# The opening of a decoder layer: x in four loads, small vectors ahead of the modulation blocks, sums of squares on TensorE, early dummy instructions

### What does this kernel compute?

```python
def rmsnorm(x, g):
    y = x * lax.rsqrt(jnp.mean(x * x, axis=-1, keepdims=True) + 1e-6)
    return y * g

def short_conv_mixer(h, w_in, w_conv, w_out):
    b_gate, c_gate, xh = jnp.split(h @ w_in, 3, axis=-1)
    return (b_gate * causal_dwconv(c_gate * xh, w_conv)) @ w_out

def conv_ffn(h, w_up, w_conv, w_down):
    u, g = jnp.split(h @ w_up, 2, axis=-1)
    return (jax.nn.silu(causal_dwconv(u, w_conv)) * g) @ w_down

cond = jax.nn.silu(c)
sh1, sc1, gt1, sh2, sc2, gt2 = split(cond @ ada_w + ada_b, 6)
h = rmsnorm(x, ln_mix_g) * (1.0 + sc1) + sh1
x = x + gt1 * short_conv_mixer(h, sc_in, sc_conv, sc_out)
h = rmsnorm(x, ln_ffn_g) * (1.0 + sc2) + sh2
x = x + gt2 * conv_ffn(h, ffn_up, ffn_conv, ffn_down)
```

### Which lines change?

x is loaded in four pieces of two chunks each, in place of two. The small vectors (`cols`) are loaded right behind x, ahead of the first two `ada` blocks. Each pair of squared chunks is summed on TensorE (four groups of columns for a chunk, accumulated over 8 chunks in PSUM), in place of four additions on VectorE and one summing pass on TensorE; the warm-up products are divided anew, with 9, 8 and 13 in place of 14, 9 and 8. ScalarE applies Silu to c between the second and the third pair of squares. It runs a Silu on one column before all else, and GpSimd a power on one column. ScalarE copies rstd before it makes the first `w_hi`, and VectorE reads that copy for the first chunk too, not PSUM; VectorE takes the mean after silu(c) is there, and makes the first `w_lo` after the normalised chunks 0 and 1.

```diff
@@ sync
             sp.dma_start(c_row, c_in).then_inc(c_loaded, 16)
-            for i in range(2):
-                ks = slice(i * NK // 2, (i + 1) * NK // 2)
+            for i in range(NK // 2):
+                ks = slice(2 * i, 2 * i + 2)
                 sp.dma_start(x[:, ks, :], x_in[:, ks, :]).then_inc(x_loaded[i], 16)
+            sp.dma_start(cols[:], cols_in).then_inc(const_loaded, 16)
...
-                if k == 0:
-                    sp.dma_start(cols[:], cols_in).then_inc(const_loaded, 16)
@@ gpsimd
-            pool.memset(minus_half[:], -0.5)
+            pool.memset(minus_half[:], -0.5).then_inc(half_made, 1)
+            pool.wait_ge(half_made, 1)
+            pool.tensor_tensor(pow_warm[:], minus_half[:, 0:1], minus_half[:, 0:1], ALU.mult).then_inc(half_made, 1)
+            pool.wait_ge(half_made, 2)
+            pool.tensor_tensor(pow_warm[:], pow_warm[:], minus_half[:, 0:1], ALU.pow).then_inc(half_made, 1)
             pool.memset(ones[:], 1.0).then_inc(consts_made, 1)
@@ scalar
-                act.wait_ge(x_loaded[i // 2], 16)
+                act.wait_ge(x_loaded[i], 16)
...
-                if stage == 0:
-                    act.wait_ge(xr_made, 1)
-                else:
-                    act.wait_ge(rstd_spread, 2)
+                act.wait_ge(rstd_spread, stage + 1)
...
-            for i in range(NK // 2):
+            act.wait_ge(half_made, 1)
+            act.activation(act_warm[:], minus_half[:, 0:1], ACT.Silu)
+            for i in range(NK // 4):
                 square_pair(i)
             act.wait_ge(c_spread, 1)
             act.activation(cond[:].rearrange("p (b n) -> p b n", b=2), ps[:, 0:2, :], ACT.Silu).then_inc(cond_made, 1)
-            split(0)
+            for i in range(NK // 4, NK // 2):
+                square_pair(i)
             act.wait_ge(bias_made, 1)
             for k in range(NK):
                 make_scale(0, k)
-                if k > 0 and k not in RAW_UNITS:
+                if k == 0:
+                    copy_rstd(0)
+                if k not in RAW_UNITS:
                     split(k)
                 make_shift(0, k)
-                if k == 0:
-                    copy_rstd(0)
                 make_first_h(k)
                 make_first_h_hi(k)
@@ vector
-            def add_pair(i):
...
             def make_xr(k):
-                dve.wait_ge(rstd_spread if k == 0 else rstd_copied, 1)
-                dve.tensor_tensor(h_in(k), x[:, k, :], ps[:, RSTD, 0:N1] if k == 0 else rstd[:], ALU.mult).then_inc(xr_made, 1)
+                dve.wait_ge(rstd_copied, 1)
+                dve.tensor_tensor(h_in(k), x[:, k, :], rstd[:], ALU.mult).then_inc(xr_made, 1)
...
-            for i in range(1, NK // 2 + 1):
-                add_pair(i)
             dve.wait_ge(const_loaded, 16)
-            take_mean(0)
...
             dve.wait_ge(cond_made, 1)
+            take_mean(0)
             for k in range(NK):
                 add_up(2 * k)
                 add_up(2 * k + 1)
                 if k == 0:
-                    split(0)
                     make_xr(0)
                 if k + 1 < NK:
                     make_xr(k + 1)
-                if k > 0 and k not in RAW_UNITS:
+                if k not in RAW_UNITS:
                     split(k)
@@ tensor
+            def sum_pair(i):
+                pe.wait_ge(pair_squared, i + 1)
+                for k in (2 * i, 2 * i + 1):
+                    sum_squares(0, x_squares(i)[:, k % 2 * N1:(k % 2 + 1) * N1], k == 0, k == NK - 1)
...
-            warm_up(14)
-            pe.wait_ge(squares_added, NK // 2)
-            sum_squares(0, 0, True, True)
+            sum_pair(0)
+            sum_pair(1)
             warm_up(9)
+            sum_pair(2)
+            sum_pair(3)
+            warm_up(8)
             spread_rstd(0)
-            warm_up(8)
+            warm_up(13)
             pe.wait_ge(cond_made, 1)
```

More of the change, by code:

```diff
@@ L215, in build_program @@
         minus_half = sb("minus_half", [P, 4])
+        pow_warm = sb("pow_warm", [P, 1])
+        act_warm = sb("act_warm", [P, 1])
         ident = sb("ident", [P, P])
@@ L278, in build_program @@
         const_loaded, c_loaded = sem("const_loaded"), sem("c_loaded")
-        x_loaded = [sem(f"x_loaded{i}") for i in range(2)]
+        x_loaded = [sem(f"x_loaded{i}") for i in range(NK // 2)]
         raw_loaded = [sem(f"raw_loaded{i}") for i in range(RAW)]
@@ L285, in build_program @@
         w_lo_made = sem("w_lo_made")
+        half_made = sem("half_made")
         consts_made, bias_made, cond_made = sem("consts_made"), sem("bias_made"), sem("cond_made")
-        c_spread, squares_added = sem("c_spread"), sem("squares_added")
+        c_spread = sem("c_spread")
         ada_done, scale_made, gate_made = sem("ada_done"), sem("scale_made"), sem("gate_made")
@@ L410, in square @@
                 if d >= SQ_RING:
-                    act.wait_ge(summed, 1 + d - SQ_RING + 1)
+                    act.wait_ge(summed, NK + d - SQ_RING + 1)
                 act.activation(sq[:, d % SQ_RING, 0:N2], x[:, d, HALO:N1], ACT.Square).then_inc(squared, 1)
@@ L608, in make_gate @@
                                   ALU.add).then_inc(gate_made, 1)
-            def add_pair(i):
[L612 to L620, removed]
             def take_mean(stage):
                 groups, size = groups_of(stage)
-                dve.wait_ge(summed, 1 if stage == 0 else 1 + NK)
+                dve.wait_ge(summed, (stage + 1) * NK)
                 dve.tensor_scalar(mean_sq[0:size, 0:groups], ps[0:size, SUMS:SUMS + groups, 0:1].rearrange("p g n -> p (g n)"),
@@ L887, in first_product, with sum_squares @@
                     op.then_inc(w_used, 1)
-            def sum_squares(stage, slot, first, last):
+            def sum_squares(stage, squares, first, last):
                 groups, size = groups_of(stage)
                 for g in range(groups):
-                    op = pe.matmul(ps[0:size, SUMS + g, 0:1], sq[:, slot, g * size:(g + 1) * size], ones[:, 0:1],
+                    op = pe.matmul(ps[0:size, SUMS + g, 0:1], squares[:, g * size:(g + 1) * size], ones[:, 0:1],
                                    start=first, stop=last)
                 op.then_inc(summed, 1)
+            def sum_pair(i):
+                pe.wait_ge(pair_squared, i + 1)
+                for k in (2 * i, 2 * i + 1):
+                    sum_squares(0, x_squares(i)[:, k % 2 * N1:(k % 2 + 1) * N1], k == 0, k == NK - 1)
             def sum_chunk(d):
                 pe.wait_ge(squared, d + 1)
-                sum_squares(1, d % SQ_RING, d == 0, d == NK - 1)
+                sum_squares(1, sq[:, d % SQ_RING, 0:N2], d == 0, d == NK - 1)
             def spread_rstd(stage):
```

### Where does the old version spend its time?

One profiled execution on the slowest core, in us unless ns is written; L12 is line 12 of the kernel. 1 busy time (PEld: TensorE's weight loads), 2 busy tenths in 40 slices (PEclk: granted clock), 3 DMA queues, 4 the chain that ended last, 5 costly groups with the idle time before them and its releaser, 6 DMA issues.

```text
span 321.1 us, 7024 instructions; the slowest of 8 cores (319.6 to 321.1 us)
## 1 busy us (share of the span) xinstructions
PE 303.3 (94%) x2440; PEld 294.8 (92%) x2440; DVE 242.5 (76%) x410; ACT 167.0 (52%) x296; POOL 3.9 (1%) x10
## 2 busy tenths in 40 slices
PE   6977679999999999989999999999999999999996
PEld 3877578899999999989999999999999999999996
DVE  0689993889997999899779999977877774445510
ACT  0555545464436477767486866646465563333300
POOL 1200000000000000100000000000000000000000
PEclk9999999999999999999999999999999999999999
DMA  5999999999999999996538688877586657755000
GB/s 142 317 320 339 333 324 322 318 312 319 336 322 339 314 320 333 336 311 193 200 129 263 249 253 251 298 232 246 185 282 189 203 186 235 230 184 132 29 25 17
DMA packets 22645, 79.20 MB, mean 247 GB/s; under 512 B 2513, under 2 KB 3665, under 8 KB 22610
## 3 DMA queue, kind: packets, MB, share of 16 engines
q1 hardware_dynamic: 22610, 78.75, 76.0%
HBM read 77.69 MB, written 1.05 MB: 245 GB/s over the span
## 4 chain that ended last, share of the span: by engine, by line
PE 67%; DVE 9%; DMA 9%; issue 7%; ACT 6%; SPq 2%; DVEq 0%; ACTq 0%
PE ps L867 21%; PE ps L871 20%; PE ps L870 20%; DMA raw<-weights 6%; PE ps L879 6%; DVE ada L601 4%; DMA cols_sb<-cols 3%; ACT w_hi L419 2%; DVE w_lo L663 2%; SPq L364 1%; DVE h_lo L656 1%; ACT h_hi L456 1%; ACT shift L444 1%; DVE h L646 1%; ACT sq L451 1%
## 5 line engine op out<-in xcount | busy, mean ns | idle before, releaser
L867 PE MATMUL ps<-h_hi,w_hi 128*128 128x258 f32 (+2 forms) x448 | 127.3, 284 | 9.2 <-DVE h_lo L637 8.0
L870 PE MATMUL ps<-h_lo,w_hi 128*128 128x258 f32 (+2 forms) x448 | 125.8, 281 | 0.0
L871 PE MATMUL ps<-h_hi,w_lo 128*128 128x258 f32 (+2 forms) x448 | 125.6, 280 | 0.0
L419 ACT ACTIVATE w_hi<-raw 128x1024 fp32r<-128x1024 f32 x92 | 96.4, 1052 | 33.9 <-PE ps L867 25.6
L663 DVE TENSOR_TENSOR w_lo<-raw,w_hi 128x1024 fp32r<-128x1024 f32 x92 | 111.0, 1217 | 2.7 <-ACT w_hi L419 2.4
L867 PEld LDWEIGHTS ps<-h_hi,w_hi 128*128 128x128 f32 x448 | 84.2, 188 | 11.5 <-issue 11.4
L871 PEld LDWEIGHTS ps<-h_hi,w_lo 128*128 128x128 f32 x448 | 84.5, 189 | 0.0
L870 PEld LDWEIGHTS ps<-h_lo,w_hi 128*128 128x128 f32 x448 | 84.1, 188 | 0.1
L867 PE MATMUL ps<-mid_hi,w_hi 128*128 128x256 f32 (+2 forms) x288 | 81.0, 281 | 0.9 <-DVE mid_lo L707 0.9
L871 PE MATMUL ps<-mid_hi,w_lo 128*128 128x256 f32 (+2 forms) x288 | 80.2, 278 | 0.0
L870 PE MATMUL ps<-mid_lo,w_hi 128*128 128x256 f32 (+2 forms) x288 | 80.2, 278 | 0.0
(11 more groups left out here) (82 smaller groups left out, 207.6 us busy)
## 6 DMA issues: line engine op xcount, KB each, us to landing
raw<-weights SPq DMA_DIRECT2D x98, 512.0 KB, 6.5
ada<-ada_t SPq DMA_DIRECT2D x48, 512.0 KB, 14.4
x<-x_t SPq DMA_DIRECT2D x2, 520.0 KB, 6.9
out_t<-work SPq DMA_DIRECT2D x8, 128.0 KB, 3.5
cols_sb<-cols SPq DMA_DIRECT2D x1, 77.5 KB, 9.7
work<-c_row SPq DMA_DIRECT2D x1, 4.0 KB
```

Source lines behind the costliest of these rows:

```text
L419: act.activation(w_hi[:, n % SPLIT, :], raw[:, n % RAW, :], ACT.Copy).then_inc(w_hi_made, 1)
L867: first = pe.matmul(out_cols, hi, v_hi, start=start, stop=False)
L870: pe.matmul(out_cols, hi, v_lo, start=False, stop=False)
L871: op = pe.matmul(out_cols, lo, v_hi, start=False, stop=stop)
```

### How fast was the old version?

| | before |
|---|---|
| times of two runs | 322.91 and 357.93 us (median 340.42) |
| profiled execution, its own time | 322.64 us |
| its span, slowest core | 321.1 us (cores: 319.6 to 321.1) |
| granted TensorE clock, by core | 0.989 to 1.000 of full speed |
| TensorE matmul busy | 303.3 us, 94% of the span |
| VectorE busy | 242.5 us, 76% |
| ScalarE busy | 167.0 us, 52% |
| DMA | 79.20 MB, mean 247 GB/s |
| chain that ended last | TensorE 67%, VectorE 9%, DMA 9%, issue 7%, ScalarE 6% |

### What did the forecast say?

TensorE is nearly always busy after the first 20 us, so only an earlier first product helps: 1.7 us gained, DMA leaving 1.0 or less, 0.8 kept, 322.9 to 322.1 us, range 320.0 to 324.0.

### Did it help?

Run time went up by 1.1%.

The change makes the kernel slower: the ratio of the new time to the old is 1.0112, with a 95% interval of 1.0082 to 1.0143. That is about 3.6 us on 323. The lowest runs are 326.51 us after and 322.75 us before; the profiled execution took 327.12 us against 322.64.

A forecast was written before the change was run, and what follows sets the result against it.

The forecast's parts named there:

- rstd copied at about 14.5 us: Head, norm strand: squares earlier, four VectorE additions gone, cols some 3 us sooner, power warm, so rstd is copied about 14.5 us.
- the first weight block would bound the head: Head, weight strand: the first weight block still lands at 15.06 us, with the norm off this path.
- first product at 18.4: Head: from 15.06, split 1.06, shift 0.4, h 0.7, h_hi 0.5, h_lo and hand-over 0.6; first product 1.7 us earlier.
- a change over 2% out of reach: Whole run: over 2% needs 6.5 us, about a third of the head; faster 0.015, within 2% 0.965, slower 0.02.
- strongest way to a slower run: First steps: idle TensorE and fewer warm-ups drop the clock; a few steps at half speed cost about 4 us, 327 us.
- DMA would cap what a faster head gives: First stage: sixth weight block lands about 38.8, split at 39.76; slack 1.0 us shrinks the 1.7 us head start.

### Why was the prediction wrong?

**The main cause.** Moving the sums of squares from four VectorE additions to TensorE, with products of ones in line amid them and behind them, made TensorE the slowest strand of the head. Before, 8 records summed the squares in 0.60 us. Now 64 do: 7.2 us at the slow rate. Products of ones stand amid them (4.19 us) and between them and the spread (3.76 us), all in one order, so that work that should fill waits became work that is waited for. With the sums and the old division of the products of ones put back and all the rest of the change kept, the first h_lo came at 18.8 to 20.1 us and the time was that of the kernel before (ratio 0.9985, interval 0.9906 to 1.0065; cores at full clock 319.7 to 321.0 us). With only the sums moved in the kernel before, and the products of ones divided as in the changed one, it took 329.09 us, with h_lo at 24.6 to 27.6 us. The larger part of the loss lies in the products of ones: with the sums left on TensorE and only the 9 and the 8 products of ones taken out, the power started at 14.53 us and not at 18.48, and the median core at full clock took 320.9 us, 1.2 us more than with the kernel before on the same chip. How their part divides between the nine and the eight was not tried.

**The step that failed.** The prediction had rstd copied at about 14.5 us; it was copied at 23.38 on the slowest core and at 19.52 on the fastest. It counted what leaves VectorE (four additions) and gave no time to what enters TensorE. The price could be read from the trace of the kernel before: 8 records in 0.60 us at the fast rate, times eight, is 4.8 us, and 18 records of ones, 2.25 us, stand among them. From 6.9 us on, when TensorE is free, this alone puts the mean at 14 us and, with the power and the spread behind it, the copy of rstd past 17, even at the fast rate. The forecast that the first weight block would bound the head fell with it; ScalarE never waited for that block. It did not hold without the sums on TensorE either: with them put back, rstd was copied at 16.14 us on core 3 and the first w_hi made behind it at 16.42, so that h_lo came at 18.96 us, where the prediction's times would put it at about 17.8 (first product at 18.4, less 0.6 for h_lo and the hand-over). The change had put that copy ahead of w_hi.

The prediction called a change over 2% out of reach, as it would need 6.5 us. The time did stay within 2% (1.12%), but not for that reason: the head of the slowest core alone moved by 6.66 us, and 2.2 us of that did not reach the end.

**Where 6.7 us of the head went.** From core 5 before to core 0 after, the first h_lo moved from 19.55 to 26.21 us, by 6.66 us. The start of the power moved from 14.06 to 18.48, by 4.42 us: sums and nine products of ones. The gap from there to the spread went from 2.30 to 2.99 us, 0.69 us, because eight products of ones outlast the power (1.91 us). The spread itself took 1.81 us and not 1.08, 0.73 us. From its end to h_lo 2.93 us passed and not 2.11, 0.82 us, since the first w_hi is now made after rstd is copied and not while it is awaited.

**The slow rate.** The prediction's strongest way to a slower run had the clock fall in the first steps of the products, at 327 us and with a small chance. That its time was nearly right is luck: the steps did not run slow (on core 0 the rate had risen by about 26 us, ahead of the first product), and the slow rate was that of the head before them. On core 0 TensorE ran at the slow rate through the whole head, 0.233 us for a record of the products of ones, where the 18 behind the sum had 0.125 before; on cores 2 and 4 the rate rose at about 13 to 14 us, their h_lo came at 22.57 and 22.35 us, and they ended at 321.7 and 321.6 us, 3.9 and 4.0 us before core 0. The Trainium skill, in TensorE: Matmul & The Clock Gate, "Part 1: The HAM clock gate", says that "the default state is throttled, and activity releases the throttle"; the traces agree in that each core began slow and rose under work (0.233 and 0.125 us for a record of ones), but on core 0 TensorE was busy without a gap from 6.91 us and rose only at about 26. The amount of work weighs more for the run as a whole. With the 9 and the 8 products of ones taken out, all of the sums ran at the slow rate and the power still started at 14.53 us on every core, and full-clock cores took 320.7 to 322.0 us. With the nine moved ahead of the sums, the rate rose early on four cores (321.7 to 322.6 us) and not on the other four (325.1 to 325.4 us), and the run took 326.94 us.

**Why an earlier head brings nothing either.** The prediction said that DMA would cap what a faster head gives. This was right in kind. From the first h_lo to the end, all eight cores of the changed kernel took 299.1 to 299.4 us, whether h_lo came at 22.35 or at 26.22 us: there each microsecond of the head is one of the run. (The 13 products of ones behind the spread cost nothing that shows: they held the first product on core 0 until 27.57 us, and on core 4 nothing waited for them.) The cores of the kernel before, with h_lo at 18.4 to 19.7 us, took 300.5 to 301.8 us for the same rest, so an early head loses 1 to 2.6 us again. In the chain of waits from 60 to 150 us, weight and modulation blocks in flight hold 19.7% on core 5 before, and 30.8% (20.2% and 10.6%) on the core that ended at 319.7 us with the sums put back; on cores 0 and 4 of the changed kernel they are not among its lines. Such a share alone is no lost time: without the 9 and the 8 products of ones it was 31.2% on core 4, at 320.9 us, and this core took 299.4 us from h_lo on. What is lost shows in TensorE's busy time. The table of stretches (length; busy time with records of PE, PEld, DVE, ACT and POOL; granted clock; DMA share; GB/s), first core 5 before:

```profile
46.00:60.00 14.00, 13.25 (x69) 11.60 (x70) 8.63 (x17) 7.94 (x19) 0.00 (x0) 1.00 1.00 321
...
140.00:160.00 20.00, 18.67 (x153) 18.12 (x152) 17.36 (x43) 13.30 (x29) 0.00 (x0) 1.00 0.69 223
```

Then core 0 after:

```profile
46.00:60.00 14.00, 12.36 (x74) 11.07 (x73) 10.02 (x19) 7.39 (x18) 0.00 (x0) 1.00 0.74 238
...
140.00:160.00 20.00, 19.60 (x162) 19.24 (x161) 18.89 (x42) 13.29 (x29) 0.30 (x1) 1.00 0.86 294
```

After the late head DMA was no longer saturated from 46 to 60 us (share 0.74, and 1.00 before), which fits buffers that were full but does not show it, and TensorE, busy for 18.67 of 20 us from 140 to 160 us before, was now busy for 19.60. From 100 to 160 us in all it was idle for 1.85 us before and 0.40 us after. So of 6.66 us lost in the head 4.5 us reached the end (325.6 against 321.1 us). A somewhat earlier head gave as little: on core 3, with the sums put back, h_lo came at 18.96 and not at 19.55 us, and the span was 319.7 against 320.0 us.

The size of this allowance stays open. With 12 more products of ones ahead of the spread in the kernel before, full-clock cores of one run ended 2.0 us later for 2.0 us of delay, with no DMA in their chain even at an h_lo of 19.72 us; and with the 14 ahead of the sum taken out, a core with h_lo at 19.42 us took 299.4 us from there to the end. These two runs were on another chip than those with the sums put back or the 9 and 8 taken out. Their full-clock cores got 337 to 343 GB/s in the first stage (20 to 46 us), against 331 on core 5 before; but three cores with the sums put back had 335 to 338 GB/s and still took 299.9 to 300.7 us from h_lo on. So it is not shown that the rate of DMA sets the allowance.

### What carries over to other kernels?

An operation moved to an idle engine costs the records it becomes there, times their duration at the rate that this engine has at that moment, and then everything that stands behind it in that engine's order: price both before the saving is counted. Filler work that keeps an engine's clock up must end before the work that is on the path is ready; put it where the engine would wait in any case, and compare its length at the slow rate with that wait. Leaving fillers out can be worth more than the rate that they keep up: it was worth 3 to 5 us of the run here. In a head where two strands meet, look at which strand the new order makes the later one, on the slowest core and not only on one.

### What did the runs show of the hardware?

The granted clock shown for the head was 1.00 on cores whose records of products of ones took 0.233 us each, before the first rise. After a first rise it showed the fall too: 0.50 from 15 to 20 us, while records of ones took 0.235 us, on a core of the kernel with the nine products moved ahead of the sums. Before the first rise only the durations of equal work tell the rate.

After one-column products alone the rate was low. With no products of ones ahead of them, 7.20 us of them back to back left it low on all eight cores; and on the four cores where it had risen before them or at their start, it fell to 0.50 between 13 and 15 us, while they ran or as they ended. Products of ones raised it at moments that differ from core to core: with 18 records of them after the same start at 6.9 us, four cores rose within or soon after them, and the other four only after 21 us, when the one-column records and 16 more records of ones had run.

A record of a one-column product costs about half of one with 128 columns. At the fast rate 32 of them took 2.00 us, 0.063 us each, where 128 columns took 0.125; at the slow rate 0.115 and 0.233 us. The Trainium skill, in TensorE: Matmul & The Clock Gate, "Back-to-back issue gap", says that in a stream of weight loads and products the spacing "is set by *both* ops"; the traces agree. Each one-column record stands beside a weight load of 65 columns. In the spread, where 65 columns move on a weight load of 128, records follow each other at 0.114 us at the fast rate (8 in 0.91 us, from 16.36 to 17.27 us on core 5 before), nearly as far apart as with 128 and 128.
